# Attention row sums: two copies replaced by adds, two side blocks in place of four, eight probability buffers

**Trace summary.** The page is one execution under the profiler, slowest core; times in us unless marked ns, Lnnn a source line. Parts: engine busy times, 40 slices in busy tenths (PEclk is TensorE's granted clock), DMA queues, the critical chain, the costliest instruction groups (busy, mean ns, idle before and its releaser), DMA issues.

```text
span 2582.4 us, 56260 instructions; the slowest of 8 cores (2565.8 to 2582.4 us)
## 1 busy us (share of the span) xinstructions
PE 2442.9 (95%) x17783; PEld 1139.4 (44%) x17899; DVE 1911.5 (74%) x2179; ACT 1651.5 (64%) x1746; POOL 547.9 (21%) x462
## 2 busy tenths in 40 slices
PE   4889877799999999999999999999999999999999
PEld 1334432454444444444444444444555544444444
DVE  4667657599999999999999999955221277735981
ACT  3555547599999999999999999933111134412440
POOL 3455546400000000000000000013433224422440
PEclk8999999899999999999999999999999999999999
DMA  8988870442111120302112030040454226864754
GB/s 172 202 208 221 211 201 12 100 99 75 26 51 50 27 75 2 96 5 70 31 46 55 22 80 9 16 81 1 86 66 49 62 51 74 108 104 79 90 73 112
DMA packets 236871, 206.44 MB, mean 80 GB/s; under 512 B 110128, under 2 KB 191408, under 8 KB 236336
## 3 DMA queue, kind: packets, MB, share of 16 engines
q0 software_dynamic: 92368, 70.04, 20.3%
q1 hardware_dynamic: 144224, 132.80, 18.3%
HBM read 217.77 MB, written 46.66 MB: 102 GB/s over the span
## 4 chain that ended last, share of the span: by engine, by line
PE 80%; DVE 5%; DMA 5%; issue 3%; POOL 2%; ACT 2%; SPq 2%; DVEq 0%; POOLq 0%; ACTq 0%; another core or an unknown queue 0%
PE psum L335 29%; PE psum L899 9%; PE psum L901 8%; PE psum L920 8%; PE psum L903 8%; PE psum L929 8%; PE psum L1162 6%; DVE big L1463 3%; ACT big L1172 2%; DMA kT_keep<-big 2%; POOL big L1915 2%; PE psum L938 1%; PE psum L941 1%; DMA big<-xkv 1%; DMA big<-xn_keep 1%
## 5 line engine op out<-in xcount | busy, mean ns | idle before, releaser
L1172 ACT ACTIVATE big<-psum,big 128x1024 bf16<-128x1024 f32 (+3 forms) x1134 | 1201.2, 1113 | 264.7 <-PE psum L335 233.0
L335 PE MATMUL psum<-big 128*128 128x512 bf16 (+4 forms) x5688 | 1083.3, 346 | 113.5 <-DVE big L1550 30.0
L1472 DVE TENSOR_TENSOR big<-big 128x1024 f32<-128x1024 bf16 (+4 forms) x994 | 1118.8, 1202 | 30.1 <-ACT big L1172 24.6
L335 PEld LDWEIGHTS psum<-big 128*128 128x128 bf16 x5775 | 508.4, 98 | 674.6 <-issue 193.6
L1172 ACT ACTIVATE big<-psum 128x1024 bf16<-128x1024 f32 (+6 forms) x379 | 287.7, 787 | 470.9 <-PE psum L335 422.4
L1463 DVE SCALAR_TENSOR_TENSOR big<-psum,big 128x1023 f32<-128x1023 f32 (+5 forms) x435 | 356.3, 843 | 62.7 <-ACT big L1172 30.4
L899 PE MATMUL psum<-big 64*128 64x512 bf16 x1024 | 385.9, 377 | 1.0 <-DMA big<-kT_keep 0.7
L900 PE MATMUL psum<-big 64*128 64x512 bf16 x1024 | 386.2, 377 | 0.0
L902 PE MATMUL psum<-big 64*128 64x512 bf16 x1024 | 386.0, 377 | 0.0
L901 PE MATMUL psum<-big 64*128 64x512 bf16 x1024 | 386.0, 377 | 0.0
L904 PE MATMUL psum<-big 64*128 64x512 bf16 x1024 | 385.8, 377 | 0.0
(11 more groups left out here) (92 smaller groups left out, 1812.4 us busy)
## 6 DMA issues: line engine op xcount, KB each, us to landing
big<-wup POOLq DMA_DIRECT2D x44, 512.0 KB, 6.1
big<-xkv POOLq DMA_DIRECT2D x16, 1024.0 KB, 14.1
kT_keep<-big SPq DMA_DIRECT2D x64, 256.0 KB, 6.6
v_keep<-big SPq DMA_DIRECT2D x64, 256.0 KB, 6.8
big<-kT_keep SPq DMA_DIRECT2D x64, 256.0 KB, 2.9
big<-kT_keep SPq DMA_DIRECT2D x128, 128.0 KB, 3.5
big<-v_keep SPq DMA_DIRECT2D x64, 256.0 KB, 3.9
big<-wdn POOLq DMA_DIRECT2D x16, 704.0 KB, 8.8
```

The source lines that it names most:

```text
L335: inst = e.matmul(out, lhsT=l, rhs=rh, start=(i == 0), stop=(i == len(pairs) - 1))
L1172: return e.activation(out=out, in_=in_, func=func, **kw)
L1472: return e.tensor_tensor(out=out, in0=in0, in1=in1, op=op)
```

**Starting point.**

| | us |
|---|---|
| three runs | 2580.17, 2704.93, 2770.68 |
| the profiled execution, its own time | 2583.92 |
| its span, slowest of 8 cores | 2582.4 |
| spans of the eight cores | 2565.8 to 2582.4 |
| TensorE busy | 2442.9 (95%) |
| VectorE busy | 1911.5 (74%) |
| ScalarE busy | 1651.5 (64%) |
| GpSimd busy | 547.9 (21%) |

**Task.**

```python
def attend(q_blk):
    s = jnp.einsum('bqhd,bkhd->bhqk', q_blk, k).astype(jnp.float32) * scale
    p = jax.nn.softmax(s, axis=-1).astype(v.dtype)
    return jnp.einsum('bhqk,bkhd->bqhd', p, v)
...
merged = gates[:, :, 0, :] * y_a + gates[:, :, 1, :] * y_b
```

**Modification.** The accumulators are no longer begun by copying kt 0 and 1; the first operation on each is kt 2 plus kt 0 and kt 3 plus kt 1. Tiles kt 60 and 61 go from the side blocks to the adds, so that kt 62 and 63 are left on the side. The two side blocks that come free become probability buffers 7 and 8. They lie in the space of `wkv`, which the next stage's tiles reuse, so that two waits of loads for that stage change too.

```diff
--- before.py
+++ after.py
@@ -213,9 +213,10 @@
 
     KT = mem.alloc(S, BF16, "B")
     VV = mem.alloc(S, BF16, "B")
-    NP = 6
-    Pall = mem.alloc(NP * 1024, BF16, "B")
-    Pb = [Pall[:, i * 1024:(i + 1) * 1024] for i in range(NP)]
+    NP = 8
+    Pall = mem.alloc(6 * 1024, BF16, "B")
+    wkv_all = wkv.rearrange("p k n -> p (k n)")
+    Pb = [Pall[:, i * 1024:(i + 1) * 1024] for i in range(6)] + [wkv_all[:, i * 1024:(i + 1) * 1024] for i in (2, 3)]
     accS = mem.alloc(2048, F32, "B")
     accF = mem.alloc(1024, F32, "B")
     rinv = mem.alloc(1024, F32, "B")
@@ -340,21 +341,21 @@
 
     SUM_AT = {64 * b + 66: b for b in range(2 * H - 1)}
     BL = 2 * H - 1
-    PX = [wkv.rearrange("p k n -> p (k n)")[:, i * 1024:(i + 1) * 1024] for i in range(4)]
+    PX = [wkv.rearrange("p k n -> p (k n)")[:, i * 1024:(i + 1) * 1024] for i in range(2)]
 
     def is_side(n):
 
-        return n < 64 * BL and n % 64 >= 60
+        return n < 64 * BL and n % 64 >= 62
 
     def prob(n):
 
         b, kt = divmod(n, 64)
-        return PX[kt - 60] if is_side(n) else Pb[(60 * b + kt) % NP]
+        return PX[kt - 62] if is_side(n) else Pb[(62 * b + kt) % NP]
 
     def added(n):
 
         b, kt = divmod(n, 64)
-        return 60 * b + kt + 1
+        return 60 * b + (kt + 1 if kt < 2 else kt - 1)
 
     TURN, USER = {}, []
     for _n in range(3):
@@ -610,7 +611,9 @@
             e.dma_start(out=KX[0:64, cs], in_=kT_d[h, 64:128, cs]).then_inc(d_kst[u % 3], 16)
             e.dma_start(out=KX[64:128, cs], in_=kT_d[h, 0:64, cs]).then_inc(d_kst[u % 3], 16)
             e.dma_start(out=VV[:, cs].rearrange("p (n d) -> p n d", n=8), in_=v_d[8 * i:8 * i + 8, :, h * 128:(h + 1) * 128].rearrange("n p d -> p n d")).then_inc(d_vst[u % 3], 16)
-        e.wait_ge(p_sum, BL)
+        e.wait_ge(p_fold, BL + 1)
+        e.wait_ge(p_pv, N_ALL)
+        e.wait_ge(p_v2a, N_ALL)
         e.dma_start(out=bsb, in_=bs_d.partition_broadcast(128)).then_inc(d_csp, 16)
         e.wait_ge(p_s, N_ALL)
         for i in (4, 0, 1, 2, 3):
@@ -937,8 +940,8 @@
             o = half * 512
             inst = e.matmul(PB[bank], lhsT=onesf, rhs=accF[:, o:o + 512], start=True, stop=b == BL, skip_group_check=True)
             if b < BL:
-                for i in range(4):
-                    inst = e.matmul(PB[bank], lhsT=ones, rhs=PX[i][:, o:o + 512], start=False, stop=i == 3, skip_group_check=True)
+                for i in range(2):
+                    inst = e.matmul(PB[bank], lhsT=ones, rhs=PX[i][:, o:o + 512], start=False, stop=i == 1, skip_group_check=True)
             if half == 1:
                 inst.then_inc(p_sum, 1)
 
@@ -1375,7 +1378,7 @@
                     e.wait_ge(p_pv, n - 63)
                     e.wait_ge(p_v2a, n - 63)
             elif n >= NP:
-                m = n - NP - (4 if kt < NP and b > 0 else 0)
+                m = n - NP - (2 if kt < NP and b > 0 else 0)
                 e.wait_ge(p_pv, m + 1)
                 e.wait_ge(p_v2a, m + 1)
                 e.wait_ge(p_acc, added(m))
@@ -1706,16 +1709,16 @@
             b, kt = divmod(n, 64)
             half = accS[:, kt % 2 * 1024:(kt % 2 + 1) * 1024]
             e.wait_ge(p_exp, n + 1)
-            if kt < 2:
+            if kt < 4:
                 if b > 0:
                     e.wait_ge(p_fold, b)
-                e.tensor_copy(out=half, in_=prob(n)).then_inc(p_acc, 1)
+                tt(half, prob(n), prob(n - 2), ALU.add).then_inc(p_acc, 1)
             else:
                 e.wait_ge(p_acc, added(n) - 2)
                 tt(half, prob(n), half, ALU.add).then_inc(p_acc, 1)
 
         def fold(b):
-            e.wait_ge(p_acc, added(64 * b + (63 if b == BL else 59)))
+            e.wait_ge(p_acc, added(64 * b + (63 if b == BL else 61)))
             if b > 0:
                 e.wait_ge(p_sum, b)
             tt(accF, accS[:, 0:1024], accS[:, 1024:2048], ALU.add).then_inc(p_fold, 1)
@@ -1739,7 +1742,7 @@
                 fold(b - 1)
                 take_b(b - 1)
             for i in (n, n + 1):
-                if not is_side(i):
+                if i % 64 >= 2 and not is_side(i):
                     add(i)
             if n - 6 in SUM_AT:
                 normalise(SUM_AT[n - 6])
```

**Predicted.** The prediction took VectorE to become the bound in attention in place of TensorE: 2584 us plus 7 us in attention plus 10 us at the stage's end, about 2600 us; range 2576 to 2620 us.

**Effect.** The changed kernel takes 2603.73 us (median of 4 runs, 2602.61 to 2611.18). The kernel before took 2578.59 and 2580.17 us in its two fast runs, and the ratio leaves out its two slow ones, 2704.93 and 2770.68 us.

The account below looks back on a forecast made before the run.

Parts of the forecast that it names:

- the cost at the end: End of the attention stage: input loads wait for the last fold, go out some 10 us later, TensorE waits: + 10 us.
- The bound moves from TensorE to VectorE: Each attention block: VectorE's chain becomes about 73.7 us against 73.20, TensorE pauses about 1.3 us; 14 periods cost 7 us.
- What TensorE alone would give back: Each block's sum: four fewer bf16 matmuls, 0.86 us of TensorE; 13 us back over 15 blocks if TensorE set the pace.
- the best case, 2581 us: Whole kernel if TensorE stays the bound: 2584 - 13 + 10 = 2581 us.
- The eight buffers relieve a wait that hardly exists: Probability buffers in attention: going to eight relieves a wait that hardly exists; no size given.
- The rival, slower adds because data lie elsewhere: VectorE's adds in attention: 1.137 to 1.19 us each, 51 us more, 2651 us; slower by over 2% given 0.05.

**Why the total came out near 2600 us and the cost at the end of the stage did not.**

The main cause of the measured 1.0101 is that the loads for the next stage go out later and all together, which costs 16.9 us behind attention; the second is VectorE's longer chain in attention, 7.0 us. Attention, from the first to the last copy of the output bank, takes 1108.4 us where it took 1101.4, on every core. The part behind it takes 912.4 us where it took 895.5 (means of 8 cores). With the two buffers in the space of the later stage's tiles taken away and the old waits back, the part behind was 895.1 us, attention still 1108.4 us, and the ratio 1.0022 [1.0006, 1.0037]. With only the input loads issued as early as before the change, the part behind was 902.4 us and the ratio 1.0065 [1.0043, 1.0087].

**The bound moves from TensorE to VectorE: right.** The forecast was that VectorE's chain from ScalarE's restart to the fold would outgrow the 1.26 us of slack ahead of the copy, so that the block goes from 73.20 to about 73.7 us and TensorE pauses some 1.3 us. Measured: 73.72 us and a pause of 1.43 us. The terms of the forecast hold too: from the end of the fold to TensorE's first matmul of the sum 0.24 us (forecast 0.3, an estimate for which the trace before had no row), from there to VectorE's restart 7.27 us (forecast 7.14, counted from the copy), then 64.81, 0.17 and 1.23 us. With two adds taken out of that chain the block fell to 72.76 us and attention to 1094.8 us; with two taken out ahead of the restart attention stayed at 1108.4 us. It is the place in the chain that counts.

**What TensorE alone would give back: wrong by half.** The forecast valued four matmuls of 0.216 us less at 0.86 us a block, 13 us in all. Where VectorE was out of the way, the block fell by 0.44 us and attention by 6.6 us. The other half came back as a wait of 0.44 us for ScalarE to empty the PSUM slot of the next scores, which TensorE did not have to wait for before the change. In the change as it stands this step cost nothing, since VectorE's chain was the longer one; it made the best case, 2581 us, too good.

**The eight buffers relieve a wait that hardly exists: right.** With six of them attention was 1108.4 us too.

**The cost at the end: right in its mechanism, mis-sized, 10 us forecast and 16.9 measured.** This is the step that failed. The forecast took the cost to be the lateness of the loads alone, and put nothing for a longer landing or for TensorE's clock. The loads of the normalised input stand behind a wait that now asks for the last fold and go out 9.7 us later, close to the forecast. What was left out: the first of them then landed after 11.1 us and not 4.5 (core 4), 6.6 us more, because the bias row, which used to be loaded one block earlier, was now issued just ahead of it in the same queue. With the bias row behind it, it landed in 5.0 us (mean of 8 cores, against 10.7, and 5.0 before the change), though wsT, the other load that used to come one block earlier, was still issued beside it. With wsT put off behind the weight loads it landed in 7.7 us; how much of the delay is wsT's own stays open, as the weight loads then went out in its place. By the Trainium skill, "DMA: Bandwidth & Descriptors", section "Queues, rings and completion order", a DMA engine takes the descriptors of one ring in order and goes round between the queues that have work; the 5.0 us with the bias row behind agree with the order within a ring, and no run here tests the turns between queues by themselves. Neither order made the kernel faster: the load put off was waited for later, and the part behind attention took 920.6 and 921.4 us. The last 2.1 us are TensorE's clock: after the 16.43 us without work it was granted 0.50, the 1.2 GHz level, for its first four us or so (to 1705 us), and 32 matmuls took 9.16 us in place of 7.07. The Trainium skill says in "TensorE: Matmul & The Clock Gate", section "What's actually happening", that an idle TensorE falls to half its clock; the trace agrees.

**The rival, slower adds because data lie elsewhere: no.** 57 operations took 64.81 us, 1.137 us each, as before. Only the first four of a block, among them the two that now read two probability blocks, took 4.84 us where four ordinary ones took 4.63.

So the total was 2600 us forecast against 2603.73 measured, and the added time 17 us forecast against some 26. That the total came so close is in part luck: the forecast started from 2584 us, the profiled execution, while the runs of the kernel before that the ratio counts took 2578.59 and 2580.17 us. A start some 4.6 us too high made up for part of the 7 us that the cost at the end lacked. One part stays unsplit: attention and the part behind it explain 24 of the 26 us, and the start of attention differs between cores and runs by more than the rest.

**What to carry to other kernels.**

When three engines are within some 5% of each other (TensorE, VectorE and ScalarE busy for 1133.76, 1085.08 and 1077.93 of 1140 us here), busy time doesn't say what an added operation costs: find each engine's last wait in the period and ask on which side of it the operation lands. Here 2.3 us of VectorE's work taken out of every block were worth 0.96 us a block behind that wait (13.6 us in all) and nothing ahead of it. A saving on the bounding engine is worth no more than the slack of the next resource it runs into, here half of it.

Putting a buffer into the space of a later stage's tile lengthens that stage's loads' waits, and every load behind the wait in the same queue with them. Price three things there: how much later the first load goes out, what else is now issued at the same moment, and the clock after the pause; and where a load is moved forward look at what it is put ahead of: with the input loads issued as early as before, the kernel won 10 of 17 us only, since the bias row, now behind them in the queue, was waited for.

**What the runs showed of the hardware.**

The DMA of 512 KB that brings the first part of the input landed after 4.4 to 6.2 us on the eight cores before the change, and after 7.7 to 15.2 us when a load of 512 KB was issued some 0.45 us ahead of it in its own queue and one of 258 KB beside it in another. With the 512 KB load issued behind it, it landed after 4.5 to 5.7 us, the other still beside it.

On one of the chips six cores of eight showed a granted TensorE clock of 0.81 from 560 to 600 us and of 0.86 from 600 to 700 us and then 1.00 again, with TensorE busy nearly all the time. The cause is not known. The rows are windows of core 0 in the kernel with the input loads issued first; 0.81, 0.86 and 1.00 are the granted clock. Attention took 1121.7 us there, against 1108.3 us on cores 6 and 7 of the same run:

```profile
560.00:600.00 40.00, 39.94 (x286) 18.46 (x284) 30.93 (x26) 32.62 (x31) 0.00 (x0) 0.81 0.01 2
600.00:700.00 100.00, 99.56 (x780) 41.87 (x778) 87.76 (x75) 86.69 (x81) 0.00 (x0) 0.86 0.25 65
700.00:800.00 100.00, 98.58 (x896) 43.83 (x892) 97.54 (x88) 96.39 (x92) 0.00 (x0) 1.00 0.13 33
```

Recorded durations overlap: an add is recorded with 1.22 us (mean 1219 ns in the table of groups) but follows the one before it after 1.137 us, and sums over a chain have to use the second number.
